# Fifty-six products of zeros on TensorE ahead of the first inputs of a decoder trunk

### What is the reference?

```python
for l in range(DEPTH):
    h = _rmsnorm(x, g_mix[l])
    z = h @ w_in[l]                       # (256, 1024) @ (1024, 2724)
    ...                                   # MLA, dilated, forgetting, differential attention
    x = x + y @ w_out[l]
    h = _rmsnorm(x, g_ffn[l])
    if l % 2 == 0:
        x = x + _swiglu(h, w_ffn_gate[l // 2], w_ffn_up[l // 2], w_ffn_down[l // 2])
    else:
        x = x + _moe(h, w_router[l // 2], w_exp_gate[l // 2], w_exp_up[l // 2], w_exp_down[l // 2])
return _rmsnorm(x, g_final)
```

### What does the change do?

GpSimd first clears columns 0 to 511 of both halves of `acts` (128 partitions x 1,024 elements) and signals it. `acts` holds the rounded activations of the feed-forward parts and lies in memory that the mixers also use. TensorE waits for that signal and then issues, ahead of its wait for the first inputs, 56 products of zeros into bank 5 of PSUM: 12 of 256 columns, 10 pairs of 192 and 96 columns, and 24 of 96 columns (`P` is 128, `SLOTS` is 96, `FW` is 512). Nothing reads the bank before other products overwrite it.

```diff
+        warm_in = sem("warm_in")
...
+            pool.memset(acts[:, :, 0:FW].bitcast(F32), 0.0).then_inc(warm_in, 1)
             link(pool.memset(half_neg[:, :], -0.5))
             for l in range(DEPTH):
                 mixer(l)
...
+            def warm_up():
+
+                pe.wait_ge(warm_in, 1)
+                high, low = acts[:, 0, 0:P], acts[:, 1, 0:P]
+                both, one = acts[:, 0, 0:2 * SLOTS], acts[:, 0, 0:SLOTS]
+                wide = ps[:, 5, 0:2 * SLOTS]
+                narrow = ps[:, 5, 0:SLOTS]
+                for i in range(12):
+                    pe.matmul(ps[:, 5, 0:2 * P], high, acts[:, i % 2, 0:2 * P], start=True, stop=True)
+                for i in range(10):
+                    pe.matmul(wide, high, both, start=(i == 0), stop=False, skip_group_check=True)
+                    pe.matmul(narrow, low, one, start=False, stop=(i == 9), skip_group_check=True)
+                for i in range(8):
+                    pe.matmul(narrow, high, one, start=(i == 0), stop=False)
+                    pe.matmul(narrow, high, acts[:, 0, SLOTS:2 * SLOTS], start=False, stop=False)
+                    pe.matmul(narrow, low, one, start=False, stop=(i == 7))
+
+            warm_up()
             pe.wait_ge(first_in, FIRST_IN)
             pe.transpose(ps[:, 7, 0:GAIN_HEAD], g_rows[0:GAIN_HEAD, :], ident[0:GAIN_HEAD, 0:GAIN_HEAD]).then_inc(g_ps, 1)
```

### What does the profiler show before the change?

One profiled execution on the slowest core, in us unless ns is written; L12 is line 12 of the kernel. 1 busy time (PEld: TensorE's weight loads), 2 busy tenths in 40 slices (PEclk: granted clock), 3 DMA queues, 4 the chain that ended last, 5 costly groups with the idle time before them and its releaser, 6 DMA issues.

```text
span 1421.0 us, 18679 instructions
## 1 busy us (share of the span) xinstructions
PE 1395.4 (98%) x7176; PEld 1178.2 (83%) x7176; DVE 1188.2 (84%) x1383; ACT 1008.5 (71%) x1240; POOL 79.9 (6%) x90
## 2 busy tenths in 40 slices
PE   8999999999999999999999999999999999999996
PEld 7788999988788888888888888888888888888884
DVE  6975655557966989999999999999999999999995
ACT  4664444444764878888878888888887888888883
POOL 0210000000211200100000010000000000000000
PEclk9999999999999999999999999999999999999998
DMA  8534852253625999999999999999999999999950
GB/s 297 211 117 163 327 191 75 90 186 119 223 74 199 412 407 411 397 409 374 362 408 381 365 391 392 377 369 397 372 364 387 390 386 381 391 363 388 412 209 33
DMA packets 187028, 433.51 MB, mean 305 GB/s; under 512 B 7918, under 2 KB 14836, under 8 KB 186932
## 3 DMA queue, kind: packets, MB, share of 16 engines
q1 hardware_dynamic: 183748, 421.93, 78.7%
q0 software_dynamic: 2752, 8.71, 2.1%
q10 hardware_dynamic: 432, 1.57, 0.3%
HBM read 425.75 MB, written 6.46 MB: 304 GB/s over the span
## 4 chain that ended last, share of the span: by engine, by line
PE 95%; DVE 2%; ACT 1%; DMA 0%; issue 0%; SPq 0%; POOL 0%; POOLq 0%; ACTq 0%
PE ps L1766 88%; PE ps L1892 1%; PE ps L2125 1%; PE ps L1857 1%; PE ps L1873 1%; DVE E L1313 1%; PE ps L1966 1%; DVE split L1492 1%; ACT E L954 0%; PE ps L1757 0%; PE ps L1936 0%; PE ps L2098 0%; DMA ring_a<-in_w_in 0%; PE ps L2174 0%; PE ps L1949 0%; PE ps L1939 0%
## 5 line engine op out<-in xcount | busy, mean ns | idle before, releaser
L1766 PE MATMUL ps<-split,hTs 128*128 128x512 f32 (+2 forms) x3456 | 800.3, 389 | 0.4
L1766 PEld LDWEIGHTS ps<-split,hTs 128*128 128x128 f32 x3456 | 636.9, 188 | 127.8 <-issue 3.3
L1492 DVE TENSOR_TENSOR split<-ring_a,split 128x1024 fp32r<-128x1024 f32 (+2 forms) x480 | 576.1, 1215 | 99.0 <-ACT split L1048 36.2
L1059 ACT ACTIVATE split<-ring_a 128x1024 fp32r<-128x1024 f32 x384 | 406.8, 1061 | 95.9 <-PE ps L1766 95.7
L1492 DVE TENSOR_TENSOR split<-ring_b,split 128x1024 fp32r<-128x1024 f32 x322 | 389.0, 1222 | 66.8 <-ACT split L1048 35.5
L1766 PE MATMUL ps<-split,acts 128*128 128x512 f32 x1584 | 370.4, 390 | 0.0
L1059 ACT ACTIVATE split<-ring_b 128x1024 fp32r<-128x1024 f32 x288 | 304.7, 1061 | 75.3 <-PE ps L1766 75.3
L1766 PEld LDWEIGHTS ps<-split,acts 128*128 128x128 f32 x1584 | 296.4, 188 | 61.1
L1766 PE MATMUL ps<-hTs,split 128*128 128x256 f32 x1056 | 128.3, 283 | 0.9 <-DVE hTs L1492 0.9
L1766 PEld LDWEIGHTS ps<-hTs,split 128*128 128x128 f32 x1056 | 127.5, 192 | 1.7 <-DVE hTs L1492 1.3
L927 ACT ACTIVATE split<-ring_a 128x1024 fp32r<-128x1024 f32 (+2 forms) x64 | 60.1, 977 | 12.6 <-PE ps L1766 7.7
(11 more groups left out here) (202 smaller groups left out, 590.0 us busy)
## 6 DMA issues: line engine op xcount, KB each, us to landing
ring_a<-in_w_exp_gate SPq DMA_DIRECT2D x32, 2048.0 KB, 10.5
ring_a<-in_w_exp_up SPq DMA_DIRECT2D x32, 2048.0 KB, 10.6
ring_a<-in_w_exp_down SPq DMA_DIRECT2D x32, 2048.0 KB, 10.7
ring_b<-in_w_exp_gate SPq DMA_DIRECT2D x24, 2048.0 KB, 10.5
ring_b<-in_w_exp_up SPq DMA_DIRECT2D x24, 2048.0 KB, 11.5
ring_b<-in_w_exp_down SPq DMA_DIRECT2D x24, 2048.0 KB, 11.4
ring_a<-in_w_in SPq DMA_DIRECT2D x8, 2048.0 KB, 8.6
ring_a<-in_w_out SPq DMA_DIRECT2D x4, 2048.0 KB, 10.9
```

Source lines behind the costliest of these rows:

```text
L1059: act.activation(ex_unit(v)[0], ex_part(c, u), ACT.Copy).then_inc(hi_done, 1)
L1492: dve.tensor_tensor(dst, src, high.bitcast(F32), ALU.subtract).then_inc(signal, 1)
L1766: ins = pe.matmul(dst, a[ia], b[ib], start=(first and i == 0), stop=(last and i == 2))
```

### How fast was the old version?

| | before |
|---|---|
| device time, median of 3 runs | 1425.87 us (1422.67 to 1426.3) |
| span of the profiled execution | 1421.0 us |
| TensorE products (PE) busy | 1395.4 us, 98% |
| TensorE weight loads (PEld) busy | 1178.2 us, 83% |
| VectorE busy | 1188.2 us, 84% |
| ScalarE busy | 1008.5 us, 71% |
| GpSimd busy | 79.9 us, 6% |
| TensorE's share of the chain that ended last | 95% |
| granted TensorE clock, mean | 0.996 |

### Did it help?

New time over old: 1.0057, so slower.

| | before | after |
|---|---|---|
| device time, median | 1425.51 us (4 runs, 1422.67 to 1426.3) | 1433.02 us (4 runs, 1428.48 to 1435.14) |
| ratio after / before | | 1.0057, 95% interval 1.0036 to 1.0077 |
| span of the profiled execution | 1421.0 us | 1426.7 us (this execution's device time: 1428.48) |
| TensorE products busy | 1395.4 us | 1403.0 us |
| mean granted TensorE clock | 0.996 | 0.995 |

The kernel is slower by 0.57%. The profiled execution is the fastest of the four, so the trace explains 5.7 us of its own, and the rest of the median needs the runs further down.

The account below looks back on a forecast made before the run. TensorE was taken as bound by transfers at the start. About 5.5 us of zeros, a first product half a microsecond late and quicker products after it netted -0.3 us (-1 to +1): 1425.6 us, between 1421.5 and 1429.5.

Parts of the forecast that it names:

- the price of the zeros: At the start on TensorE: 8,256 columns of zeros cost 3.8 us at 0.46 ns a column, 8.0 us at 0.97 ns.
- the mix of clocks: During the zeros: slow and quick paces mixed make about 5.5 us, from about 2 us to near 7.5 us.
- what comes back: First six products save 1.3 us; with transposes and four later products perhaps 2.3 us, part taken back by VectorE.
- nothing happens after 17 us: After the start: the change acts only on the first 17 us or so, leaving the other 1,400 us alone.
- The way out that was named: At the start: narrow products cost double per column, zeros end at 11 us or later, not all made up: 1429 us.

### Why was the prediction wrong?

The prediction was 1425.6 us, no change, with a range up to 1429.5. Measured were 1433.02 us, and 1431.35 us when repeated, against 1425.5 and 1425.0: a loss of 6 to 7.5 us.

**The main cause.** The 56 products of zeros end 4.4 to 8.8 us after the first inputs, ahead of which they should have been done. Those land at 5.2 us. The zeros end at 9.6 to 10.3 us in the four profiled executions, all of the lower half of the times, and by the trace of a kernel with the same start at 13.9 us in those of the upper half. TensorE's transposes of x stand behind the zeros, and VectorE and ScalarE can prepare the activations only from what it has transposed. So everything behind is 2.7 to 3.4 us late, or about 7.5 us. With all but the twelve wide products taken away the loss is gone (1425.62 us against 1425.0). With no products at all, and TensorE held back until about 10 us by memsets, 4.0 us of loss remain. So for the lower half the delay alone makes the loss, and nothing else about the products is needed.

**The step that failed: the price of the zeros.** The prediction priced them by the column, at 0.46 to 0.97 ns, and came to about 5.5 us. They took 7.9 to 8.6 us in the quick executions and 12.2 us in the other kind. 44 of the 56 have 192 or 96 columns, and for these the column is not what is paid: 24 products of 96 columns were spaced 0.11 us at the full clock, and 24 of 256 columns 0.12 us. Each product also loads 128 columns of weights. The pace of 2.86 us for 24 products of 260 columns, 0.12 us each, was read as a price per column when narrower products cost nearly as much. At the half clock the single products start 0.21 us apart, with 96 columns and with 256 alike, so 56 of them cost 12 us if the clock does not rise. The Trainium skill, TensorE: Matmul & The Clock Gate, section LDWEIGHTS (loading the stationary operand), gives the time of a weight load as its columns divided by 1.2, in ns, which is 107 ns for 128 columns. The spacing in the trace agrees with that at the full clock (0.11 us) and not at the half clock (0.21 us).

**The step that failed: the mix of clocks.** The prediction's 5.5 us take the clock to rise during the zeros in every execution. With 56 products of 96 columns the clock stayed at its lower level for all of the 12 us in the profiled execution, and five of six executions lay at 1432.9 us or more. With 56 products of 256 columns all six lay between 1428.9 and 1430.9 us, though these have 2.7 times the columns, and the clock was up at 5.8 us. The changed kernel has twelve wide products and then narrower ones, and falls into two equal groups, 1428 to 1430 and 1433 to 1435 us. In the lower group the clock is up at 4.8 to 6.3 us. A kernel with the same start and extra work much later showed the other case, products of 96 columns 0.21 us apart until 13.9 us and the clock up at 17.4 us. The Trainium skill, TensorE: Matmul & The Clock Gate, section What's actually happening, says that the gate judges activity over periods which run freely and are not reset by a kernel's start. That fits with the same program going either way; no run here shows the gate's periods themselves.

**The step that failed: what comes back.** Quicker transposes and first products were put at 2.3 us, less a part for VectorE that was given no number. With only 20 wide products ahead (zeros that end at 5.9 to 6.3 us) the first 72 large products ended 0.4 us sooner, at 26.57 us instead of 26.98, and the times showed no gain (1425.25 us, ratio 1.0006). TensorE was done sooner and then waited 1.2 us for a low part of the weights, which VectorE began at 11.74 us. The prediction had named VectorE's low parts as what would take something back and did not price the wait for them. With over 4 us of delay there was little to make up for it: the first large product came 3.3 us late, not half a microsecond.

**The step that held only in part: nothing happens after 17 us.** The shift of 2.65 us goes through the next 430 us unchanged, as foreseen. But the profile after lost another 3.06 us where tokens are routed, with the granted clock at 0.50 from 462.1 to 469.0 us. Comparing just the two profiles would put that down to the change. It comes without it too: with the twelve wide products alone the routing stage had not moved late, and 16 products there took 3.70 us instead of 2.00. By its mean granted clock the kernel before loses this time in 47 of 75 executions, and its median of 1425 us has the loss in it. So most of the fall cancels between the two medians, and what remains is the start. Two products put into that stage, which hold the clock up in most executions, brought the kernel before from 1424.95 to 1422.3 us; three brought the changed kernel from 1431.35 to 1429.8 us. With three in both, the changed one is still 7 us behind (1429.8 against 1422.76 us, on two chips). The clock fell in all twelve executions of the changed kernel. So the change may make the fall more frequent, which would cost about 1 us in the mean (3 us in the third of the executions that would have kept the clock); no run tells whether it does.

**The way out that was named.** The prediction gave 1429 us for narrow products at double price and zeros that end at 11 us or later. Narrow products did cost more by the column than wide ones, and zeros that end late did make the loss. But the way out was given too small a chance and was too cheap: zeros that end at 13.9 us cost 7.5 us in the start, not 3.4, and zeros that ended at 9.6 us already cost 2.65.

### What carries over to other kernels?

Price short matmuls by the spacing of products that load weights (0.11 us at the full clock and 0.21 us at the half clock here), not by columns. Size work that fills a wait by its slowest case, at the half clock, so that it ends before the wait does. Do not count on light work to raise TensorE's clock: judged by their times and mean clocks, 56 products of 256 columns did it in all six executions and 56 of 96 columns in none. And the higher clock is worth only what the engines that feed TensorE can follow: 0.4 us here, which is no more than the spread of the start. Where a few light products and short waits follow each other in the middle of a kernel, look at the granted clock there first, in several executions. Two products of 224 and 384 columns in such waits were worth 0.1% (ratio 0.9989), while the best warm-up alone made no measurable difference (1.0006).

### What did the runs show of the hardware that was not expected?

- Fifty-six products of 96 columns, back to back for 12 us, left the clock at its lower level; with 56 of 256 columns it was up at 5.8 us. Issuing back to back did not raise it by itself.
- At the half clock a product of 96 columns is spaced 0.21 us like one of 256, twice the 0.11 us of 96 columns at the full clock.
- The clock fell for 7 to 14 us, in nine of fourteen profiled executions, in a stage in which TensorE still showed 2.96 us busy of 4.00, with matmuls of 8, 96 and 128 columns and waits of under 0.7 us. In the kernel after it was busy for 3.84 of the 4.00 us from 456 on, with the fall at 462.1 us, so the busy share gave no warning.
- The record of the granted clock shows 1.00 at the very start (0 to 4 us), where durations are those of the lower level (12 products of 256 columns in 2.93 us, against 1.44 for twelve at the later pace). The record has no entry before the clock's first rise (4.75 us in the kernel after, where the spacing of the products shrinks, and 14.3 us in the kernel before), and the view shows 1.00 until then. At the start the durations are to be believed. The first window of the kernel after:

```profile
0.00:4.00 4.00, 2.26 (x10) 2.26 (x11) 0.00 (x0) 1.28 (x1) 1.19 (x6) 1.00 0.45 146
```
